# A four-layer decoder step on eight cores: the samples' v with features on partitions, other tiles for the last projection, another gate for the first loads

### What does this kernel compute?

```python
def _layer(x, c, ...):                        # four layers; x is (tokens, 1024)
    shift, scale, gate = split(silu(c) @ w_ada + b_ada)
    h = rmsnorm(x, norm_g) * (1 + scale) + shift
    a_b, a_c, a_h, a_g, b_u, b_v, b_g, c_x, c_g, m_a, m_b, m_c = split(h @ w_in)
    conv_out, conv_new = short_conv(a_c * a_h, conv_prev, conv_w, conv_b)
    y_a = a_b * conv_out * silu(a_g)
    v = layernorm(gelu(b_v), lnv_g, lnv_b)    # over 512 features; v is an output too
    y_b = spatial_gate(gelu(b_u), v, sgu_w, sgu_b) * silu(b_g)
    # a sample has one token, so its gate is sgu_w[h, 0, 0] * v + sgu_b[h, 0]
    pm, pool_new = multiscale_pool(c_x, pool_prev)
    y_c = (pm @ pool_w + pool_b) * pool_scale * silu(c_g)
    merged = (sigmoid(m_a) * (y_a @ w_branch[0]) + sigmoid(m_b) * (y_b @ w_branch[1])
              + sigmoid(m_c) * (y_c @ w_branch[2]))
    return x + gate * (merged @ w_out), conv_new, pool_new, v
# after the last layer: y = rmsnorm(x, final_g)
```

### Which lines change?

It has three parts. First, v of the 16 samples is no longer a ninth block with tokens on partitions: 32 products of 16 columns give it with features on partitions, one product with a float32 matrix of ones sums it and its squares over partitions, VectorE does the norm in five pieces, one after each of the last five units of branch A, and the four transposes that turned v before go. Second, the last output projection of the last layer gets tiles of 512, 368 and 144 + 16 tokens instead of 384, 384 and 256 + 16; the samples are projected in one group of 64 products of 16 columns, and GpSimd scales all of tiles 0 and 1. Third, the load of the first v weights waits for the second modulation slot instead of the last of the modulation weights that go through xT; the load behind it takes over that wait.

```diff
+LAST_TILES = ((0, 512, 512), (512, 368, 368), (880, 144 + NS, 144))
...
 def blocks_of(h):
-    return [(b, 128, b * 128) for b in range(8)] + ([(8, NS, HALF)] if h == 1 else [])
+    return [(b, 128, b * 128) for b in range(8)]
...
-    return ti == 0 or (ti == 1 and kc < KC // 2)
+    return ti < 2
+
+
+def norm_tiles(l, h, nl):
+
+    return LAST_TILES if (l, h) == (nl, 1) else TILES[h]
...
+        if h == 1:
+            group("p_vs", (l,), ("vs_ge", l), (f,))
+            marks(("vs_ge", "vs_sq"), l)
...
+                if (h, m, ti) == (1, 2, 0):
+                    group("p_vq", (l,), ("vs_st", l, 8), ring="side")
+                    marks(("vs_st", "v_full"), l, 8)
...
 
-        if h == 1:
-            group("p_vt", (l,), ("mix", l), ring="side")
-            mark("mix", l)
...
+        for ti in range(len(LAST_TILES)):
+            if ti == last:
+                group("p_ws", (), ("xs",), (use("m", l, h, T_WO), use("m", l, h, T_WO + 1)))
+                mark("xs")
...
-        self.vS = self.over("vS", [NS, W], F32, "rstd", 4 * W)
+        self.vS = self.over("vS", [128, 2, 4, NS], F32, "rstd", 4 * W)
...
                     ins.then_inc(S["p_v"], 1)
+                if h == 1:
+                    bk = bank("p_vs", l)
+                    for m in range(4):
+                        for kc in range(KC):
+                            c = kc * 512 + m * 128
+                            ins = e.matmul(bk[:, m * NS:(m + 1) * NS], w[:, c:c + 128], self.hT[:, kc, HALF:HW], start=kc == 0, stop=kc == KC - 1)
+                    ins.then_inc(S["p_vs"], 1)
...
+                        if (h, m, ti) == (1, 2, 0):
+                            bk = bank("p_vq", l, ring="side")
+                            e.wait_ge(*at("vs_sq", l))
+                            e.matmul(bk[:, 0:8 * NS], self.onesF[:, :], self.vS[:, :, :, :].rearrange("p q a b -> p (q a b)"), start=True, stop=True).then_inc(S["p_vq"], 1)
...
-                if h == 1:
-                    bk = bank("p_vt", l, ring="side")
-                    e.wait_ge(S["ident_in"], 16)
-                    e.wait_ge(*at("v_full", l, 8))
-                    for m in range(4):
-                        ins = e.transpose(bk[:, m * NS:(m + 1) * NS], self.vS[:, m * 128:(m + 1) * 128], self.ident[:, :])
-                    ins.then_inc(S["p_vt"], 1)
...
+                for ti, (c0, n, n_p) in enumerate(LAST_TILES):
+                    e.wait_ge(*at("mg", l, h, KC - 1, min(ti + 1, len(tiles) - 1), 2))
+                    if n > n_p:
+                        bk = bank("p_ws")
+                        for j in range(KC):
+                            w = slot("m", l, h, T_WO + j // 4)
+                            for kc in range(KC):
+                                b = j % 4 * 8 + kc
+                                ins = e.matmul(bk[:, j * NS:(j + 1) * NS], w[:, b * 128:(b + 1) * 128], self.mg[:, kc, HALF:HW], start=kc == 0, stop=kc == KC - 1)
+                        ins.then_inc(S["p_ws"], 1)
                     for j in range(KC):
                         e.wait_ge(*landed("m", l, h, T_WO + j // 4))
-                        out_group(j, ti)
+                        out_group(j, ti, c0, n_p)
                         if ti and j < 4:
                             mean_square(nl, 1, ti - 1, (2 * j, 2 * j + 1), "bank")
...
+                if h == 1:
+                    e.wait_ge(*at("p_vs", l))
+                    e.activation(out=self.vS[:, 0, :, :], in_=got("bank", "p_vs", l)[:, 0:4 * NS].rearrange("p (a b) -> p a b", a=4), func=AF.Gelu_apprx_tanh).then_inc(S["vs_ge"], 1)
+                    e.wait_ge(*at("vs_ge", l))
+                    e.activation(out=self.vS[:, 1, :, :], in_=self.vS[:, 0, :, :], func=AF.Square).then_inc(S["vs_sq"], 1)
...
-                            o = self.v7 if blk == 7 else self.vS
-                            e.tensor_scalar(out=o[0:rows, :], in0=g[0:rows, :], scalar1=mv[0:rows, i, 0:1], scalar2=y[0:rows, i:i + 1], op0=ALU.subtract, op1=ALU.mult)
+                            e.tensor_scalar(out=self.v7[0:rows, :], in0=g[0:rows, :], scalar1=mv[0:rows, i, 0:1], scalar2=y[0:rows, i:i + 1], op0=ALU.subtract, op1=ALU.mult)
...
+                def samples_v(piece):
+
+                    tmp = self.hs[:, :, :].rearrange("p a b -> p (a b)")
+                    mean, x, y, t = tmp[:, 0:NS], tmp[:, NS:2 * NS], tmp[:, 2 * NS:3 * NS], tmp[:, 3 * NS:4 * NS]
+                    v = self.vS[:, 0, :, :]
+                    row = lambda a: a.unsqueeze(1).broadcast_to([128, 4, NS])
+                    feature = lambda off: self.colsT[:, off + l * 4:off + l * 4 + 4].unsqueeze(2).broadcast_to([128, 4, NS])
+                    if piece == 0:
+                        e.wait_ge(*at("p_vq", l))
+                        sums = got("side", "p_vq", l)[:, 0:8 * NS].rearrange("p (q a b) -> p q b a", q=2, a=4)
+                        e.tensor_reduce(out=tmp[:, 0:2 * NS].rearrange("p (q b) -> p q b", q=2), in_=sums, axis=AX.X, op=ALU.add).then_inc(S["vs_st"], 1)
+                        e.wait_ge(*at("vs_st", l, 8))
+                        step(e.tensor_scalar(out=tmp[:, 0:2 * NS], in0=tmp[:, 0:2 * NS], scalar1=1.0 / W, scalar2=None, op0=ALU.mult), "d_samp")
+                        step(e.tensor_tensor(out=t, in0=mean, in1=mean, op=ALU.mult), "d_samp")
+                    if piece == 1:
+                        step(e.scalar_tensor_tensor(out=x, in0=x, scalar=EPS, in1=t, op0=ALU.add, op1=ALU.subtract), "d_samp")
+                        guess(x, y, t, "d_samp")
+                        step(newton(x, y, t, "d_samp"), "d_samp")
+                    if piece == 2:
+                        step(newton(x, y, t, "d_samp"), "d_samp")
+                    if piece == 3:
+                        step(e.tensor_tensor(out=v, in0=v, in1=row(mean), op=ALU.subtract), "d_samp")
+                        step(e.tensor_tensor(out=v, in0=v, in1=row(y), op=ALU.mult), "d_samp")
+                        step(e.tensor_tensor(out=v, in0=v, in1=feature(O_VG), op=ALU.mult), "d_samp")
+                        e.tensor_tensor(out=v, in0=v, in1=feature(O_VB), op=ALU.add).then_inc(S["v_full"], 1)
+                    if piece == 4:
+                        e.wait_ge(*at("v_full", l, 8))
+                        step(e.tensor_tensor(out=self.mixS[:, :, :], in0=v, in1=feature(O_SA), op=ALU.mult), "d_samp")
+                        step(e.tensor_tensor(out=self.mixS[:, :, :], in0=self.mixS[:, :, :], in1=feature(O_SB), op=ALU.add), "d_samp")
...
+                        if h == 1 and 0 <= 3 * m + ti - 7 < 5:
+                            samples_v(3 * m + ti - 7)
...
-                        for v, rows in ((self.v7, 128), (self.vS, NS)):
-                            step(e.tensor_tensor(out=v[0:rows, :], in0=v[0:rows, :], in1=self.lnv[0:rows, 0, :], op=ALU.mult), "d_samp")
-                            e.tensor_tensor(out=v[0:rows, :], in0=v[0:rows, :], in1=self.lnv[0:rows, 1, :], op=ALU.add).then_inc(S["v_full"], 1)
+                        step(e.tensor_tensor(out=self.v7[:, :], in0=self.v7[:, :], in1=self.lnv[:, 0, :], op=ALU.mult), "d_samp")
+                        e.tensor_tensor(out=self.v7[:, :], in0=self.v7[:, :], in1=self.lnv[:, 1, :], op=ALU.add).then_inc(S["v_full"], 1)
...
-                if h == 1:
-                    e.wait_ge(*at("p_vt", l))
-                    for m in range(4):
-                        ins = e.tensor_scalar(out=self.mixS[:, m, :], in0=got("side", "p_vt", l)[:, m * NS:(m + 1) * NS], scalar1=col(O_SA + l * 4 + m),
-                                              scalar2=col(O_SB + l * 4 + m), op0=ALU.mult, op1=ALU.add)
-                    ins.then_inc(S["mix"], 1)
-                    e.wait_ge(*at("mix", l))
...
-                    if n > n_p:
+                    if n > n_p and (l, h) != (nl - 1, 1):
...
-                for ti in range(len(tiles)):
+                for ti in range(len(LAST_TILES)):
+                    if ti == last:
+                        xs = self.xT[:, :, SEQ:SEQ + NS]
+                        e.wait_ge(*at("p_ws"))
+                        step(e.tensor_tensor(out=self.hs[:, :, :], in0=got("bank", "p_ws")[:, 0:KC * NS].rearrange("p (a b) -> p a b", a=KC),
+                                             in1=self.modT[:, l % 2, 16:24, 1:N1], op=ALU.mult), "d_samp")
+                        e.tensor_tensor(out=xs, in0=xs, in1=self.hs[:, :, :], op=ALU.add).then_inc(S["xs"], 1)
                     for j in range(KC):
                         add_out(j, ti)
                         if ti and j == 4:
                             for piece in range(3):
                                 root(nl, 1, ti - 1, "bank", piece)
+                e.wait_ge(*at("xs"))
                 e.wait_ge(*at("xw", l, h, KC - 1, last))
-                for kc in range(KC):
-                    if not on_gpsimd(last - 1, kc):
-                        final(1, last - 1, kc)
...
             if k == ("m", 0, 0, T_V):
+                e.wait_ge(*self.landed("a", 0, 1))
```

(49 more changed lines are left out.)

### Where does the old version spend its time?

How to read it: one execution, slowest core, us unless ns; L and a number is a source line. 1 busy time by engine, 2 the same in 40 slices (tenths; PEclk the granted TensorE clock), 3 DMA queues, 4 the chain that set the end, 5 groups by cost and what they waited for, 6 DMA issues and landing times.

```text
span 2385.3 us, 43749 instructions; the slowest of 8 cores (2381.8 to 2385.5 us)
## 1 busy us (share of the span) xinstructions
PE 2315.5 (97%) x14172; PEld 1291.4 (54%) x14172; DVE 1638.3 (69%) x3303; ACT 844.0 (35%) x1576; POOL 111.8 (5%) x203
## 2 busy tenths in 40 slices
PE   2999999999999999999999999999999999999996
PEld 1444446666644445666654444566664444466664
DVE  4675676866767667776677667776676756767776
ACT  3343233433324324343233333343333432334333
POOL 0000000000000000000000000000000000000001
PEclk6999999999999999999999999999999999999998
DMA  9964465754454355565444546455444433445452
GB/s 224 177 112 73 85 124 94 105 94 81 84 101 86 71 88 95 93 104 91 79 85 85 93 81 113 74 91 99 87 85 78 76 73 74 91 83 69 90 113 81
DMA packets 54412, 225.56 MB, mean 95 GB/s; under 512 B 14960, under 2 KB 22000, under 8 KB 30896
## 3 DMA queue, kind: packets, MB, share of 16 engines
q0 software_dynamic: 26928, 192.43, 47.4%
q1 hardware_dynamic: 27264, 30.35, 4.3%
HBM read 405.14 MB, written 12.00 MB: 175 GB/s over the span
## 4 chain that ended last, share of the span: by engine, by line
PE 94%; DMA 3%; DVE 2%; issue 1%; SPq 0%; ACT 0%; DVEq 0%; ACTq 0%; POOLq 0%
PE bk L530 64%; PE bk L680 14%; PE bk L698 9%; PE bk L580 5%; DMA sb_xT<-wa 2%; PE side L544 1%; PE bk L629 1%; PE bk L643 1%; DMA sb_slot<-wm 0%; DMA sb_slot<-wa 0%; DVE sb_nwb L877 0%; DVE sb_nwb L876 0%; DVE sb_rstd L878 0%; DVE sb_xT L927 0%; DVE sb_xT L1219 0%
## 5 line engine op out<-in xcount | busy, mean ns | idle before, releaser
L530 PE MATMUL bk<-sb_hT,sb_slot 128*128 128x512 bf16 (+2 forms) x8960 | 1658.6, 338 | 1.3 <-DVE sb_tmp L882 0.7
L530 PEld LDWEIGHTS bk<-sb_hT,sb_slot 128*128 128x128 bf16 x8960 | 872.8, 98 | 687.6 <-issue 5.9
L833 ACT ACTIVATE sb_tmp<-bk 128x512 f32<-128x512 f32 (+2 forms) x480 | 247.0, 515 | 695.3 <-PE bk L530 631.9
L1168 DVE SCALAR_TENSOR_TENSOR sb_tmp<-sb_tmp,bk 128x512 f32<-128x512 f32 (+2 forms) x480 | 277.4, 583 | 298.8 <-PE bk L680 257.0
L698 PE MATMUL bk<-sb_mg,sb_slot 128*128 128x512 bf16 (+2 forms) x1280 | 226.1, 338 | 1.1 <-DVE sb_msb L890 1.1
L698 PEld LDWEIGHTS bk<-sb_mg,sb_slot 128*128 128x128 bf16 x1280 | 125.1, 98 | 99.8 <-issue 1.3
L1261 POOL DMA_DIRECT2D sb_slot<-wm x160 | 85.7, 536 | 1933.3 <-PE bk L530 1402.7
L787 ACT ACTIVATE sb_tmp<-sb_zbuf,sb_colsT 128x512 f32<-128x512 f32 (+2 forms) x80 | 58.2, 728 | 227.6 <-DVE sb_zbuf L1027 227.6
L680 PE MATMUL bk<-sb_yA,sb_slot 128*128 128x384 bf16 (+2 forms) x640 | 137.8, 338 | 0.0
L680 PE MATMUL bk<-sb_yC,sb_slot 128*128 128x384 bf16 (+2 forms) x640 | 137.8, 338 | 0.0
L680 PE MATMUL bk<-sb_yB,sb_slot 128*128 128x384 bf16 (+2 forms) x640 | 137.8, 338 | 0.0
(11 more groups left out here) (124 smaller groups left out, 1652.5 us busy)
## 6 DMA issues: line engine op xcount, KB each, us to landing
sb_slot<-wm POOLq DMA_DIRECT2D x160, 1024.0 KB, 10.1
sb_slot<-wa POOLq DMA_DIRECT2D x22, 1024.0 KB, 9.4
sb_xT<-xp SPq DMA_DIRECT2D x2, 2048.0 KB, 13.1
sb_xT<-wa SPq DMA_DIRECT2D x2, 2048.0 KB, 31.4
yp<-sb_xT SPq DMA_DIRECT2D x4, 1024.0 KB, 10.0
sb_xT<-xp SPq DMA_DIRECT2D x2, 1536.0 KB, 29.4
yp<-sb_xT SPq DMA_DIRECT2D x4, 768.0 KB, 3.5
sb_lnv<-lnv SPq DMA_DIRECT2D x8, 256.0 KB, 13.2
```

Of the source, the lines that this page charges most:

```text
L530: ins = e.matmul(bk, weights(kc), self.hT[:, kc, c0:c0 + wd], start=kc == 0, stop=kc == KC - 1)
L833: e.activation(out=gt[:, 0:n], in_=got("bank", "p_gt", *k)[:, 0:n], func=AF.Tanh, scale=0.5).then_inc(S["gt"], 1)
L1168: e.scalar_tensor_tensor(out=gt[:, 0:n], in0=gt[:, 0:n], scalar=1.0, in1=got("bank", "p_br", *k)[:, 0:n], op0=ALU.add, op1=ALU.mult).then_ ...
```

### How long did it take before?

| | |
|---|---|
| time, median of 3 runs (range) | 2390.66 us (2390.08 to 2390.81) |
| the profiled execution's own time | 2387.11 us |
| its span, slowest core | 2385.3 us |
| spans of the eight cores | 2381.8 to 2385.5 us |
| granted TensorE clock of the cores, mean | 0.987 to 0.996 |
| TensorE matmul busy | 2315.5 us (97%) |
| VectorE busy | 1638.3 us (69%) |
| ScalarE busy | 844.0 us (35%) |
| GpSimd busy | 111.8 us (5%) |
| chain of waits that ended last | TensorE 94%, DMA 3%, VectorE 2% |

### Did it help?

Run time went up by 0.51%.

The kernel after takes 2404.12 us (median of four executions) against 2390.73 us for the kernel before: the ratio is 1.0051, 95% interval 1.0038 to 1.0064, so it is slower.

A forecast was written before the change was run, and what follows sets the result against it. The prediction took TensorE to bound the kernel, with matmuls filling 97% of the span. Savings of 3.7 (narrow products), 1.5 (start) and 3.5 (tail) summed to 8.7 us, giving 2382.0 us, range 2376.5 to 2388.0.

The forecast's parts named there:

- TensorE's saving from narrow products: Samples' v in each layer: 32 products of 16 columns replace eight of 512, saving 0.9 us a layer, 3.7 us in all.
- VectorE's small operations: Norm of the samples' v: about twenty small operations replace a few 512-wide ones in a stage with some slack, priced at nothing.
- The tail: Last projection and final norm: new tiles and scaling moved to GpSimd, net gain 3.5 us.
- the terms named, 2.4 + 1 + 1 - 1.2: Tail: 2.42 us scaling moved to GpSimd, about 1 us off last root and scaling each, less 1.2 us for samples' products.
- The start: First v weights' load, 11.66 us, on which TensorE waited: issued earlier while sharing bandwidth, it gains 1.5 us.
- The way to the other side: Early load delays modulation weights some 3 us, TensorE held about 1 us a layer, GpSimd eats tail's gain; then 2391 us.

### Why was the prediction wrong?

The kernel was forecast to gain 8.7 us and lost about 13 us. The main cause is VectorE's chain in branch A of each layer's second half: the norm of the samples' v put eighteen small operations, nearly all depending on the one before, into a stretch at whose end VectorE was only 0.5 to 1.1 us ahead of TensorE. That end is the first pooling product, the first product of branch C that takes a tile from VectorE (the pooled tile). With the change of the samples' v alone the kernel was slower by a ratio of 1.0041 (about 10 us); with most of the norm's operations left out, and the same products on TensorE, it was faster than before by a ratio of 0.9983 (about 4 us).

- **TensorE's saving from narrow products: right.** The prediction took 0.9 us a layer, 3.7 us in all. With most of the norm's operations left out, 4.2 us came out between the first v product (TensorE's first product for v in the first layer) and the last projection (2268.2 against 2272.4 us). The 32 narrow products took 0.81 us.
- **VectorE's small operations "in a stage with some slack; I price that at nothing": the step that failed.** The prediction named no row for the slack. VectorE's busy time did stay nearly the same (1638.3 and 1640.3 us, 69% and 68% of the span), but what counted was when VectorE hands the first pooled tile to TensorE. The norm's pieces hold VectorE for 5.6 us in the first layer, where the operations that go from the same stretch had held it for about 2.5 us: two of 512 columns on 16 rows, 1.4 us, and four small ones with their wait, 1.1 us. Counted from the first v product of each second half, the tile came 1.4 to 2.7 us later than before, while TensorE reached it 0.6 to 0.9 us earlier. TensorE waited 1.7 to 2.7 us in each layer, 8.6 us in all.
- **Behind the wait.** After the 2.68 us of idling in the last layer the granted clock was 0.66 over 5 us, between the levels of 1.2 and 2.4 GHz, and branch C lost 1.7 us from there, where it lost 0.4 us in the layers whose clock held: about 1.3 us more for each such fall. It fell behind some of the waits in the third and fourth layers, not on the same cores in every execution, and behind none of those in the first two layers on any core. Why it fell behind some and not behind others stays open.
- **The tail: mis-sized by 6 us and with the wrong sign.** A gain of 3.5 us was forecast for the last projection's new tiles (the terms named, 2.4 + 1 + 1 - 1.2, add up to 3.2), and 2.7 us were lost (58.1 against 55.4 us). VectorE's operations of the last two roots of the final norm were taken at the speed they have alone, and that is the term that failed. Beside GpSimd's scaling an operation on 368 columns took 1.41 us in place of 0.54, and one on 160 columns 0.90 in place of 0.33. With the new tiles and the new first load but without the samples' v, and with GpSimd's passes of the final scaling cut to one column, the tail (from the last projection's first product to the end) took 50.6 us in place of 58.1. The kernel before showed this already: the second step of tile 1's root took 1.13 us beside GpSimd, the same step of tile 0's root 0.36 us.

```profile
2349.70 0.36 DVE L872 TENSOR_SCALAR sb_nwb<-sb_msb 128x384 int32<-128x384 int32 x1
...
2361.53 1.13 DVE L872 TENSOR_SCALAR sb_nwb<-sb_msb 128x384 int32<-128x384 int32 x1
```

- **The start: 1.5 us forecast, none seen.** On the slowest core of either profiled execution the load of the first v weights went out 3.2 us earlier but took 13.14 us in place of 11.66; that other loads took the difference is likely and not shown. Over eight cores the first v product starts at 55.8 us in both kernels. On four of the eight cores of the kernel before, the chain of waits to that product runs through the modulation and the norm that give h and not through this load, so an earlier load had nothing to give there.
- **The way to the other side** that was named (the norm's pieces and the side bank hold TensorE 1 us a layer, GpSimd's longer chain eats the tail's gain, 2391 us) had the right places but too small a price. From the first v product to the last projection, the kernel with the samples' v alone changed took 12.9 us more than the same kernel without most of the norm (2281.1 against 2268.2 us), 3.2 us a layer on average. The waits at the pooling product are 8.6 us of it and the slower branch C behind them some 3 us; what makes up the last 1 us stays open. The side bank held TensorE for at most 0.3 us a layer.

The Trainium skill's page "SBUF — State Buffer", section "Who interferes with whom", says that a VectorE instruction with two inputs in SBUF contends with a GpSimd instruction that reads SBUF. The trace agrees: the operations with both inputs in SBUF slowed down by a factor of 2.6 to 2.7, and five residual additions with an input in PSUM took the same 1.45 and 1.47 us with and without GpSimd's pass. It shows more than that sentence says: an int32 operation with a single input in SBUF went from 0.35 to 1.23 us as well.

### What carries over to other kernels?

Before work is put on an engine that is "69% busy", look at the next hand-over to the bottleneck: the time between the end of the producer's row and the start of the consumer's row was all the room there was, here 0.5 to 1.1 us. Price a chain of dependent small operations by the distance between their starts (0.28 us here), not by their busy time (0.17 us), and put it where nothing waits behind it. Work that moved to GpSimd was not free here: it ran beside VectorE's operations on SBUF, and those were on the path. See what VectorE does in the same stretch first.

### What did the runs show of the hardware that was not expected?

VectorE's operations on 128x16 elements start 0.28 us apart when each waits for the last, with 0.17 us busy; those on 128x64 elements 0.33 us apart with 0.22 us busy. The Trainium skill's page "VectorE: DVE Perf Modes", in its section on the TRN2 errata, says that operations that read SBUF pay a fixed cost for each instruction; the rows agree in kind, since four times the elements add only 0.05 us.

GpSimd slowed down beside VectorE too, but less. Of its eight passes of 512 columns the first four, most of the time beside VectorE's operations with an input in PSUM, took 1.26 to 1.33 us, the next two, beside the int32 operations for the greater part, 1.37 and 1.38, and the last two, beside operations with both inputs in SBUF alone, 1.56 and 1.55:

```profile
2374.14 1.26 POOL L1336 TENSOR_TENSOR sb_xT<-sb_xT,sb_rstd 128x512 f32<-128x512 f32 x1
2379.56 1.55 POOL L1336 TENSOR_TENSOR sb_xT<-sb_xT,sb_rstd 128x512 f32<-128x512 f32 x1
```

In the same stretch VectorE's operation on 368 columns took 1.41 us in place of 0.54. So running side by side cost VectorE a factor of 2.6 and GpSimd one of 1.2, and it was VectorE that was on the path.
